# A hybrid state-space and recurrent block: four reorderings and one operation moved from ScalarE to GpSimd

### What is the reference?

```python
h = concat([meta, x])                      # 16 + 2048 tokens of width 1024
proj = rmsnorm(h, norm1_w) @ w_in          # splits into z, xbc, dt_raw, g_lru, x_lru
# SSD mixer: chunks of 128 tokens, 2 groups of 8 heads
y_diag = einsum('bclsgj,bcsgjp->bclgjp', cb[..., None] * lmat, xdt)
states = einsum('bclgn,bclgjp->bcgjpn', b_c, xdt * decay_states[..., None])
prev   = scan(h * chunk_decay + states)    # the state before each chunk
y_off  = einsum('bclgn,bcgjpn->bclgjp', c_c, prev) * exp(cs)[..., None]
y_ssd  = rmsnorm((y_diag + y_off + xs * d_skip) * silu(z), norm_w)
# LRU mixer: width 1024
r, i  = sigmoid(xb @ wa + ba), sigmoid(xb @ wx + bx)
log_a = -8 * r * softplus(-lam);  a = exp(log_a)
u     = sqrt(-expm1(2 * log_a)) * (i * xr) # the root of 1 - a*a
h_t   = a_t * h_(t-1) + u_t
y_lru = rmsnorm(gelu(gate) * h_t, norm_w)
# residual, feed-forward, last norm
h = h + concat([y_ssd, y_lru]) @ w_out
u = rmsnorm(h, norm2_w)
h = h + (silu(u @ w_gate) * (u @ w_up)) @ w_down
out = rmsnorm(h, final_norm_w)[:, 16:]
```

### What does the change do?

Four orders change, and one operation changes its engine.

- In the chunk loops TensorE makes the transposes of chunk k-1 before the state and the off-diagonal product of chunk k+1, not after the second list of fills, and ScalarE copies them right after the second decay exponential. In the first group, the chunks with one fill have it in the second list, not in the first.
- TensorE adds the square sums of tile k-4, not k-3, behind the gates of tile k; those of tile 12 follow behind the loop.
- For odd k, 1 - a*a no longer comes from a second exponential on ScalarE: GpSimd multiplies a by itself, ahead of its two u products.
- GpSimd starts the loads of the first feed-forward weights once six residual adds are done, and VectorE waits for the second norm's weights where it first uses them, not ahead of the first residual add.

```diff
--- before.py
+++ after.py
@@ -297,6 +297,7 @@
         s_thi = sem("tanh_i")
         s_qe = sem("q_exp")
         s_ae = sem("a_exp")
+        s_qp = sem("a_squared")
         s_sqv = sem("q_sqrt")
         s_ib = sem("ib_gated")
         s_u = sem("lru_u")
@@ -361,7 +362,7 @@
                 m += a + b
             return lists
 
-        FILL = [spread([(1, 1)] + [(1, 1 if k in (2, 4, 6, 8, 10, 12, 14, 15) else 0) for k in range(1, 16)]),
+        FILL = [spread([(1, 1)] + [(1 if k in (2, 4, 6, 8, 10, 12, 14, 15) else 0, 1) for k in range(1, 16)]),
                 spread([(2, 1) if k % 4 == 0 else (1, 1) for k in range(16)])]
         assert FILL[0][15][1][-1] == N1 - 1 and FILL[1][15][1][-1] == NL - 1
 
@@ -578,6 +579,12 @@
                                    op1=ALU.mult).then_inc(s_wos, 1)
 
             for p in range(8):
+
+                k = 2 * p + 1
+                pool.wait_ge(s_ae, k + 1)
+                if k >= 3:
+                    pool.wait_ge(s_u, k - 2)
+                pool.tensor_tensor(out=qq[k % 3], in0=rA[k % 4], in1=rA[k % 4], op=ALU.mult).then_inc(s_qp, 1)
                 for k in (2 * p, 2 * p + 1):
                     pool.wait_ge(s_sqv, k + 1)
                     pool.wait_ge(s_ib, k + 1)
@@ -593,7 +600,9 @@
                 f0, nf = groups[q]
                 sl = q % 2
                 if q == 0:
+
                     pool.wait_ge(s_yl, 16)
+                    pool.wait_ge(s_hs, 6)
                 elif q == 1:
                     pool.wait_ge(s_olmm, 32)
                 else:
@@ -850,13 +859,14 @@
                         fill(m)
                     if k + 1 <= 16:
                         segments(g, k + 1, 1)
+                    if k >= 2:
+                        gn_transposes(g, k - 1)
+                    if k + 1 <= 16:
                         if k + 1 <= 15:
                             states(g, k + 1)
                         y_off(g, k + 1)
                     for m in lists[1]:
                         fill(m)
-                    if k >= 2:
-                        gn_transposes(g, k - 1)
                     if k + 2 <= 16:
                         scores(g, k + 2)
 
@@ -962,8 +972,8 @@
                 if k + 1 < 16:
                     lru_conv(k + 1)
                 lru_gates(k)
-                if k >= 3:
-                    lru_sums(k - 3)
+                if k >= 4:
+                    lru_sums(k - 4)
 
 
             def n2_transposes(t):
@@ -974,6 +984,7 @@
                     mt = pe.transpose(out=Pb[6 + t % 2][:, kc * 128:(kc + 1) * 128], in_=ub2[t % 2][:, kc * 128:(kc + 1) * 128], identity=ident_bf[:, :])
                 mt.then_inc(s_tp2, 1)
 
+            lru_sums(12)
             out_ssd(0)
             lru_sums(13)
             out_ssd(1)
@@ -1286,6 +1297,8 @@
 
 
             def apply2(t):
+                if t == 0:
+                    dve.wait_ge(s_nw2, 16)
                 dve.wait_ge(s_rs2, t + 1)
                 if t >= 2:
                     dve.wait_ge(s_tp2, t - 1)
@@ -1307,7 +1320,6 @@
                 dve.scalar_tensor_tensor(out=hsl, in0=P[(slot % 3) * 2 + 1][:, :], scalar=rstd_l[:, i:i + 1], in1=hsl, op0=ALU.mult,
                                          op1=ALU.add).then_inc(s_hl1, 1)
 
-            dve.wait_ge(s_nw2, 16)
             dve.wait_ge(s_rsl, 1)
             ssd_add(0)
             for slot in range(32):
@@ -1508,14 +1520,14 @@
                         fill_copy(g, m)
                     if k + 1 <= 16:
                         decays(g, k + 1, 1)
+                    if k >= 2:
+                        yt_copy(g, k - 1)
                     if k >= 1:
                         chunk_rstd(g, k)
                     if k + 1 <= 15:
                         prev_copy(g, k + 1)
                     for m in lists[1]:
                         fill_copy(g, m)
-                    if k >= 2:
-                        yt_copy(g, k - 1)
 
 
             for m, (cc, gi) in enumerate(GU):
@@ -1552,12 +1564,15 @@
                         act.wait_ge(s_scan, k - 2)
                     act.activation(out=iB[k % 4], in_=P2[2][:, :], func=AF.Tanh, bias=lvh[:, p, 6:7]).then_inc(s_thi, 1)
                     act.wait_ge(s_thr, k + 1)
-                    if k >= 3:
-                        act.wait_ge(s_u, k - 2)
-                    act.activation(out=qq[k % 3], in_=rA[k % 4], func=AF.Exp, scale=c8[:, p:p + 1], bias=c8[:, p:p + 1]).then_inc(s_qe, 1)
-                    act.wait_ge(s_qe, k + 1)
+                    if k % 2 == 0:
+                        if k >= 3:
+                            act.wait_ge(s_u, k - 2)
+                        act.activation(out=qq[k % 3], in_=rA[k % 4], func=AF.Exp, scale=c8[:, p:p + 1], bias=c8[:, p:p + 1]).then_inc(s_qe, 1)
+                        act.wait_ge(s_qe, p + 1)
                     act.activation(out=rA[k % 4], in_=rA[k % 4], func=AF.Exp, scale=hc8[:, p:p + 1], bias=hc8[:, p:p + 1]).then_inc(s_ae, 1)
                 for k in (2 * p, 2 * p + 1):
+                    if k % 2 == 1:
+                        act.wait_ge(s_qp, p + 1)
                     act.activation(out=qq[k % 3], in_=qq[k % 3], func=AF.Sqrt, scale=-1.0, bias=1.0).then_inc(s_sqv, 1)
             act.wait_ge(s_ssmm, 16)
             act.activation(out=stat[:, 6, 0:16], in_=P[6][:, 0:16], func=AF.Ln, scale=1.0 / 1024, bias=EPS).then_inc(s_lnl, 1)
```

### What did one profiled run look like?

One profiled execution on the slowest core, in us unless ns is written; L12 is line 12 of the kernel. 1 busy time (PEld: TensorE's weight loads), 2 busy tenths in 40 slices (PEclk: granted clock), 3 DMA queues, 4 the chain that ended last, 5 costly groups with the idle time before them and its releaser, 6 DMA issues.

```text
span 1372.2 us, 19827 instructions; the slowest of 8 cores (1364.4 to 1372.2 us)
## 1 busy us (share of the span) xinstructions
PE 1170.3 (85%) x6759; PEld 570.2 (42%) x6874; DVE 563.6 (41%) x767; ACT 483.1 (35%) x870; POOL 301.1 (22%) x285
## 2 busy tenths in 40 slices
PE   1889997768998789976665699999999999998886
PEld 1435554334554444432222344444444444443332
DVE  2444025551025652046666355433322333335555
ACT  3536434445335545366774123411111101112221
POOL 9401035550126652115545000000000000000000
PEclk9999999999999999988887899999999999999998
DMA  9414200000211117400000921350250062001111
GB/s 175 122 62 48 32 1 1 1 1 1 32 17 17 17 17 130 102 1 0 0 1 2 227 86 62 60 95 1 31 85 1 0 91 48 1 0 62 62 62 62
DMA packets 44816, 62.29 MB, mean 45 GB/s; under 512 B 9632, under 2 KB 34208, under 8 KB 44720
## 3 DMA queue, kind: packets, MB, share of 16 engines
q0 software_dynamic: 33072, 28.87, 15.3%
q1 hardware_dynamic: 11648, 32.14, 6.9%
HBM read 81.49 MB, written 8.39 MB: 66 GB/s over the span
## 4 chain that ended last, share of the span: by engine, by line
PE 77%; issue 7%; ACT 7%; DVE 5%; DMA 3%; POOL 0%; DVEq 0%; ACTq 0%; SPq 0%; POOLq 0%
PE P L1010 11%; PE P L1018 11%; PE P L1034 11%; PE P L873 4%; PE P L944 4%; PE P L754 4%; PE P L953 4%; PE P L630 4%; PE P L623 4%; PE P L710 3%; PE P L726 3%; PE P L906 2%; DMA arena<-w_in 2%; PE P L755 2%; PE P L915 2%
## 5 line engine op out<-in xcount | busy, mean ns | idle before, releaser
L1034 PE MATMUL P<-arena 128*128 128x512 bf16 x689 | 164.6, 393 | 17.7 <-DVE arena L1342 16.2
L1588 ACT ACTIVATE arena<-P 128x512 f32<-128x512 f32 x88 | 52.2, 597 | 334.7 <-PE P L1010 334.7
L1010 PE MATMUL P<-arena 128*128 128x512 bf16 x691 | 165.3, 379 | 0.7
L1018 PE MATMUL P<-arena 128*128 128x512 bf16 x690 | 164.9, 379 | 0.7
L1334 DVE TENSOR_TENSOR arena<-arena,P 128x512 bf16<-128x512 f32 x88 | 60.2, 687 | 226.4 <-PE P L1018 223.4
L1034 PEld LDWEIGHTS P<-arena 128*128 128x128 bf16 x704 | 66.8, 100 | 113.2 <-issue 51.8
L1342 DVE TENSOR_TENSOR arena<-arena,P 128x512 f32<-128x512 f32 x128 | 87.0, 686 | 54.9 <-PE P L1034 54.9
L1018 PEld LDWEIGHTS P<-arena 128*128 128x128 bf16 x704 | 68.9, 98 | 83.1
L1010 PEld LDWEIGHTS P<-arena 128*128 128x128 bf16 x704 | 68.6, 98 | 82.6 <-issue 0.4
L601 POOL DMA_DIRECT2D arena<-w_gate x4 | 3.7, 921 | 350.7 <-PE P L1034 225.2
L623 PE MATMUL P<-arena 128*128 128x512 bf16 (+1 forms) x234 | 51.8, 376 | 26.8 <-DMA arena<-w_in 18.5
(11 more groups left out here) (197 smaller groups left out, 1813.9 us busy)
## 6 DMA issues: line engine op xcount, KB each, us to landing
arena<-x SPq DMA_DIRECT2D x32, 512.0 KB, 3.9
out<-arena SPq DMA_DIRECT2D x16, 512.0 KB, 2.6
arena<-w_in POOLq DMA_DIRECT2D x12, 512.0 KB, 6.7
arena<-w_out SPq DMA_DIRECT2D x8, 512.0 KB, 6.8
arena<-w_gate POOLq DMA_DIRECT2D x2, 1536.0 KB, 15.3
arena<-w_up POOLq DMA_DIRECT2D x2, 1536.0 KB, 24.2
arena<-w_down POOLq DMA_DIRECT2D x2, 1536.0 KB, 31.1
arena<-w_gate POOLq DMA_DIRECT2D x2, 1280.0 KB, 15.9
```

What stands on the lines that cost most here:

```text
L1010: mm = pe.matmul(P[bg][:, :], lhsT=wgs[sl][:, kc, f * 128:(f + 1) * 128], rhs=u2T[:, kc, tg * 512:(tg + 1) * 512], start=kc == 0, stop=kc ...
L1018: mm = pe.matmul(P[bu][:, :], lhsT=wus[sl][:, kc, f * 128:(f + 1) * 128], rhs=u2T[:, kc, tg * 512:(tg + 1) * 512], start=kc == 0, stop=kc ...
L1034: mm = pe.matmul(P[4 + dh][:, :], lhsT=hb[:, f, j * 128:(j + 1) * 128], rhs=wds[sl][:, f, dh * 512:(dh + 1) * 512], start=f == 0, stop=f = ...
```

### How fast was the old version?

| | us |
|---|---|
| time, median of 3 runs | 1373.94 (1373.88 to 1398.13) |
| the profiled execution | 1373.73 |
| its span on the slowest core | 1372.2 |
| PE busy | 1170.3 (85%) |
| DVE, ACT, POOL busy | 563.6, 483.1, 301.1 |
| two even-tile scans of neighbouring pairs of the LRU stage begin at | 647.90, 666.87 |

### Did it help?

New time over old: 0.950, so faster.

The changed kernel took 1304.3 us (1303.91 to 1307.84) against 1373.9 us: a ratio of 0.950, 95% interval 0.946 to 0.954. Runs in which the cores of a die ran at a lower clock are left out of all times from here on. It is faster by about 69 us, where 42 us were forecast.

A forecast was written before the change was run, and what follows sets the result against it. TensorE was taken to bound the two chunk loops, and VectorE and GpSimd taking turns the recurrent stage's pairs. Sum: 1373.9 - 43 (chunk loops) + 8 (recurrent stage) - 7 (residual) = 1332 us, range 1318 to 1346.

The forecast's parts named there:

- The waits of the chunk loops: Two chunk loops: of TensorE's 49 us waiting for the transposes' copy and the weights, all but about 6 return: 43 us.
- The place of the square sums: Recurrent (LRU) stage: the sums' new place frees the next convolution by at most 1 us a pair of tiles.
- GpSimd's square of a: Recurrent stage: adds one product of 2.3 us to the path, 19.5; pair about 20, plus 8 us for eight pairs.
- ScalarE's relief of one exponential a pair: Recurrent stage: ScalarE's 1.2 us relief from moving the square of a lies beside the VectorE and GpSimd path.
- The shutting out: Recurrent stage: VectorE and GpSimd seem to shut each other out when both work from SBUF; one gating took 3.09 us.
- the lengths in its sum: Recurrent stage, per pair: scans 4.7, gatings 2.2, squares 1.4, u products 4.65, outputs 4.2: 17.2 us of 19.0.
- The residual and the weights: Behind the recurrent stage: first residual add no longer waits for norm weights, 7 us earlier; later feed-forward weights cost nothing.

### Why was the prediction right in direction and wrong in size?

The main cause of the measured gain is the new order of the two chunk loops: alone it took the kernel from 1375.4 to 1317.0 us on one chip. It gave 58 of the 69 us, where 43 were forecast. The waits it removes are one part, 44.5 us, and the TensorE clock that their idle time had cost is another. Two terms of the forecast's sum failed: the clock was missing from the chunk loops, and the square of a on GpSimd was priced too high, so that the LRU stage was put at 8 us longer and became 2.9 us shorter.

- **The waits of the chunk loops: right.** The step was that TensorE's 49 us of waits, for the copy of the transposes and for the weights ahead of the scores, come back but for some 6 us. With the 4.5 us that the transposes themselves waited, they were 53.6 us before and 9.1 after, so 44.5 us came back; the new waits are those of the transposes for the normalised chunk.
- **The clock: missing from the sum.** The forecast priced idle time at its own length. But four chunks of the first loop had run at a granted clock of 0.70 to 0.82 of 2.4 GHz, in part at the lower level of 1.2 GHz, and took 9.0 to 10.3 us in place of 7.33 to 7.82; in the chunk before each of them the engine had stood idle for 2.8 us. After the change the whole loop ran at 1.00. That this is the idle time's doing was shown by filling the waits of the old order with matmuls on constants: no wait ended earlier, yet the long chunks of the first loop vanished, and loop and following convolutions lost 9.3 us on the profiled core (8.6 in the mean of eight). That is most of the 15 us by which this term was too small. Which chunk falls is not shown: the second loop had such waits too, and ran at 1.00 on this core. The Trainium skill, "TensorE: Matmul & The Clock Gate", section "A second HAM failure mode: psum-queue depth-cycling", describes such swings of the clock where TensorE idles briefly and often between groups of matmuls; the trace agrees, with waits of at most 1.8 us each.
- **The rest of that term.** Beside its wait a chunk also lost some time that no row counts as waiting: chunks with two fills at full clock fell from 7.33 to 5.96 us, by 1.37 us, where the wait had been 1.2, or from 7.82, by 1.86, where it had been 1.7. For some 20 such chunks that is an estimated 3 us. 44.5 + 9.3 + 3 is 57 of the 58 us; the last 1 us is not accounted for.
- **The place of the square sums: right, slightly small.** The step was at most 1 us a pair, 8 us in all. With the square of a left on ScalarE, the new place of the sums shortened the LRU stage from 172.1 to 162.5 us, 9.6 us; with the square on GpSimd, from 176.7 to 169.2 us, 7.5 us.
- **GpSimd's square of a: right in sign, too dear.** The step was that VectorE and GpSimd shut each other out when both work from SBUF, so that their operations add up to 17.2 us a pair of tiles before and 19.5 with the square of a. The pair was put at about 20, where the moved sums alone would leave 18: a price of 16 us for eight pairs. The price is real but smaller. The square on GpSimd makes the stage 6.7 us longer with the new place of the sums (162.5 to 169.2 us) and 4.6 with the old (172.1 to 176.7), so this part of the change loses time by itself. ScalarE's relief of one exponential a pair brought no net gain, as forecast.
- **The shutting out: right; the lengths in its sum: wrong.** The shutting out holds fully. On all eight cores of the changed kernel, the one that starts second ends a fixed time after the first has ended: a gating 1.08 us after y, y 1.98 after a gating, a scan 2.15 and a square of y 0.55 after any of GpSimd's products, the square of a 1.75 after a gating or a square of y, however long they overlapped. What failed are the lengths in the sum. The square of a was put in at 2.3 us, the length of a u product, where it takes 1.75 behind another operation and 1.89 met by almost nothing; and most of the others were put in at their full length (scan 2.34, y 2.12, square of y 0.68), though one that waits needs 0.13 to 0.2 us less once the other has ended. With these lengths two scans (4.3), two gatings (2.2), two squares of y (1.1), two u products (4.55), two y (4.0) and the square of a (1.75) make 17.9 us, and the last pairs of the changed kernel take 17.9 to 18.1. Its first pairs take 18.59. The stage came out 2.9 us shorter where 8 us longer was forecast, 11 us apart.
- **Who comes first matters.** Where VectorE's gating starts ahead of GpSimd's product y, it takes 1.20 us and y 2.96; where y starts first, y takes 2.12 and the gating 2.88. The Trainium skill, "SBUF — State Buffer", section "Who interferes with whom", says that a VectorE instruction with two SBUF inputs contends with a GpSimd instruction that reads SBUF, and that the order of issue decides which of the two blocks. These rows agree. In the first pairs of the changed kernel the gating waits for ScalarE's tanh, up to 2.0 us, and y comes first; in the last pairs it waits for nothing. Of the 1.65 us between the pairs of 18.59 us and the 16.94 us with the square of a back on ScalarE, 0.72 go with this order (18.59 to 17.87, within one run) and the other 0.93 with the product itself (0.5 at the least, since the pairs there lie between 16.9 and 17.4). What made the order change in the middle of the stage is not shown.
- **The residual and the weights: right.** The step was 7 us from the first residual add no longer waiting for the norm weights. The first residual tile was issued at 754.46 us and its add began at 765.61 before, 11.2 us later; after, at 693.10 and 697.99, 4.9 us later, so 6.3 us were saved at this place. The stage behind it is 8.2 us shorter, and no feed-forward matmul waited for the weights that now start later. Of the six kernels, the three with this part of the change took 116.8 to 117.1 us there and the three without it 125.3 to 126.0; its two halves, the norm weights and the feed-forward weights, were not tried apart.

### What carries over to other kernels?

Price a wait in a matmul loop by the granted clock of the stretch as well as by its length: compare equal iterations, and where some are longer at a lower clock, removing the idle time gives that back too. A quick probe is to fill the waits with matmuls on constants. Before moving an operation to GpSimd, list what VectorE does from SBUF at that time and what waits for it. Where the two engines take turns, add up what each operation still needs once the other has ended, read from rows, and not a length borrowed from another operation. On a loop whose path runs through these turns, the relief of ScalarE did not pay for the new product: the stage is 6.7 us longer with it.

### What did the runs show of the hardware that was not expected?

Adding work made the kernel faster: with 4 to 10 extra 512-column matmuls in each chunk of a loop, the kernel went from 1375.4 to 1367.7 us (ratio 0.993 to 0.997), since TensorE kept its full clock in the first chunk loop.

VectorE and GpSimd took strict turns in the LRU stage. A scan that takes 2.34 us alone took 4.21 behind a y product, ending 2.15 us after it; a product y of 2.12 us took 2.95 behind a gating. In this kernel that holds for the gating, the scan and the squares, which read two inputs from SBUF, and for all three kinds of GpSimd product, the square of a among them; only 0.1 to 0.2 us of the start of the one passed beside the end of the other. So a length read where the engines meet (2.33 or 2.88 us for the square of a) says little of what the operation costs (1.75).
